# One layer of a hybrid decoder on eight cores: separate buffers for the first pass's input rows, and a second buffer for the samples' convolution copies

## What was changed

The five row blocks of the first pass and the token state each get a buffer and a semaphore of their own, and all six fetches are issued one behind another at the start. `Us4` gets a second buffer and a second semaphore; its copies for pair k2 wait for pair k2-2 in place of pair k2-1. The later passes fetch their rows as before.

```diff
-    U4, Us4 = [four(39168), four(43520)], four(29952)
+    U4, Us4 = [four(39168), four(43520)], [four(29952), four(11520)]
...
+    first_x = [xs[0], xs[1], at(20736, D, F32), at(24832, D, F32), at(28928, D, F32)]
+    state_x_in = at(33024, D, F32)
+    rows_of = lambda p, b: first_x[b] if p == 0 else xs[b % 2]
+    rows_in = lambda p, b: ("dma.x0", "dma.x1", "dma.xu2", "dma.xu3", "dma.xu4")[b] if p == 0 else f"dma.x{b % 2}"
...  # TensorE, the convolution
-                        q.wait_ge(*on("dma.us4", kc // 2))
+                        q.wait_ge(*on(f"dma.us4{kc // 2 % 2}", kc // 2))
...  # ScalarE and VectorE read rows_of(p, b) and wait on rows_in(p, b); VectorE, the token state:
-            q.wait_ge(*on("dma.x0", "sshift"))
+            q.wait_ge(*on("dma.state0", "shift"))
             q.wait_ge(*on("pe.hbT", 0, 4))
-            V.tensor_copy(out=hb[0:16, :], in_=xs[0][0:16, :]).then_inc(*done("dve.hbs"))
+            V.tensor_copy(out=hb[0:16, :], in_=state_x_in[0:16, :]).then_inc(*done("dve.hbs"))
...  # SyncE
+        def norm_first():
+            for b in range(nblk(0)):
+                E.dma_start(out=first_x[b][0:rows(b), :], in_=xsrc(0, b)).then_inc(*done(rows_in(0, b), "norm", 0, b, by=16))
+            E.dma_start(out=state_x_in[0:16, :], in_=sshift[:, :]).then_inc(*done("dma.state0", "shift", by=16))
+            q.wait_ge(*on("dve.h32", 0))
+            E.dma_start(out=shift_s[:, :], in_=junk[3:64:4, :]).then_inc(*done("dma.shift", 0, by=16))
...  # SyncE, the convolution's copies in the first pass
-                    if k2 >= 1:
-                        q.wait_ge(*on("pe.conv", p, 2 * k2 - 1))
+                    if k2 >= 2:
+                        q.wait_ge(*on("pe.conv", p, 2 * k2 - 3))
                     for cq in range(2):
                         for j in range(2):
-                            E.dma_start(out=Us4[64 * j:64 * j + 64, :, cq, 0:544], ...)
+                            E.dma_start(out=Us4[k2 % 2][64 * j:64 * j + 64, :, cq, 0:544], ...)
...
-        norm(0)
+        norm_first()
```

More of the change, by code:

```diff
@@ L799, in conv @@
                             for cq in range(2):
-                                m = P.matmul(s4(psb[k][cq * 64:cq * 64 + 64, 0:64]), lhsT=Dt[kc % 3][:, g * 2 + cq, :], rhs=Us4[:, kc % 2, cq, :].rearrange("p (s c) -> p s c", c=34)[:, :, 2 * g:2 * g + 4], start=(g == 0), stop=(g == 15))
+                                m = P.matmul(s4(psb[k][cq * 64:cq * 64 + 64, 0:64]), lhsT=Dt[kc % 3][:, g * 2 + cq, :], rhs=Us4[kc // 2 % 2][:, kc % 2, cq, :].rearrange("p (s c) -> p s c", c=34)[:, :, 2 * g:2 * g + 4], start=(g == 0), stop=(g == 15))
                     m.then_inc(*done("pe.conv", p, kc))
@@ L1086, in norm_block @@
         def norm_block(p, b):
-            r, xi, c = rows(b), b % 2, 50 + 2 * b
-            q.wait_ge(*on(f"dma.x{xi}", "norm", p, b))
-            A.activation(out=junk[0:r, :], in_=xs[xi][0:r, :], func=AF.Square, accum_out=st[0:r, c:c + 1]).then_inc(*done("act.row:ssq", p, b))
+            r, c = rows(b), 50 + 2 * b
+            q.wait_ge(*on(rows_in(p, b), "norm", p, b))
+            A.activation(out=junk[0:r, :], in_=rows_of(p, b)[0:r, :], func=AF.Square, accum_out=st[0:r, c:c + 1]).then_inc(*done("act.row:ssq", p, b))
             rms(r, st[0:r, c:c + 1], None, st[0:r, c + 1:c + 2], ("act.row:ssq", p, b), ("norm", p, b))
@@ L1424, in norm_block @@
             if b == 4 or (p == LASTP and b == 3):
-                V.scalar_tensor_tensor(out=junk[0:r, :], in0=xs[xi][0:r, :], scalar=st[0:r, c + 1:c + 2], in1=gain[0][0:r, :], op0=ALU.mult, op1=ALU.mult).then_inc(*done("dve.h32", p))
-            V.scalar_tensor_tensor(out=hb[0:r, :], in0=xs[xi][0:r, :], scalar=st[0:r, c + 1:c + 2], in1=gain[0][0:r, :], op0=ALU.mult, op1=ALU.mult).then_inc(*done("dve.hb", p, b))
+                V.scalar_tensor_tensor(out=junk[0:r, :], in0=rows_of(p, b)[0:r, :], scalar=st[0:r, c + 1:c + 2], in1=gain[0][0:r, :], op0=ALU.mult, op1=ALU.mult).then_inc(*done("dve.h32", p))
+            V.scalar_tensor_tensor(out=hb[0:r, :], in0=rows_of(p, b)[0:r, :], scalar=st[0:r, c + 1:c + 2], in1=gain[0][0:r, :], op0=ALU.mult, op1=ALU.mult).then_inc(*done("dve.hb", p, b))
         def norm_first():
@@ L1779, in norm @@
                     q.wait_ge(*on("dve.hb", p, b - 2))
-                elif p > 0:
+                else:
                     q.wait_ge(*on("pool.X1", p - 1, b))
                 E.dma_start(out=xs[xi][0:r, :], in_=xsrc(p, b)).then_inc(*done(f"dma.x{xi}", "norm", p, b, by=16))
[L1783 to L1786, removed]
+                if p == LASTP and b == 3:
                     q.wait_ge(*on("dve.h32", p))
                     E.dma_start(out=shift_p[0:1, :], in_=junk[127:128, :]).then_inc(*done("dma.shift", 1, by=16))
-            if p == 0:
-                q.wait_ge(*on("dve.hb", 0, 4))
-                E.dma_start(out=xs[0][0:16, :], in_=sshift[:, :]).then_inc(*done("dma.x0", "sshift", by=16))
         def states():
@@ L1826, in conv @@
                     q.wait_ge(*on("dve.u", p, 2 * k2 + 1, 1, 0))
-                    if k2 >= 1:
-                        q.wait_ge(*on("pe.conv", p, 2 * k2 - 1))
+                    if k2 >= 2:
+                        q.wait_ge(*on("pe.conv", p, 2 * k2 - 3))
                     for cq in range(2):
                         for j in range(2):
-                            E.dma_start(out=Us4[64 * j:64 * j + 64, :, cq, 0:544], in_=uexs[64 * cq:64 * cq + 64, ks, j:j + 544]).then_inc(*done("dma.us4", k2, by=16))
+                            E.dma_start(out=Us4[k2 % 2][64 * j:64 * j + 64, :, cq, 0:544], in_=uexs[64 * cq:64 * cq + 64, ks, j:j + 544]).then_inc(*done(f"dma.us4{k2 % 2}", k2, by=16))
         gain_load(0, 0, 0)
-        norm(0)
+        norm_first()
         for p in range(NPASS):
```

## The program it belongs to

```python
h = rms_norm(x, pre_mix_g)                     # rows of 1024, prompts and samples
proj = h @ w_in                                # GLU, r, k, v, small projections, two gates
u = u_val * sigmoid(u_gate)
ext = concatenate([conv_buf, u], axis=1)       # the last 30 rows, then the new ones
c = depthwise_conv(ext, conv_w) + conv_b       # width 31
o_a = silu(layer_norm(c)) @ w_conv_out
p_prev0 = state_shift @ w_in[:, i0:i1]         # a sample's token before its first
p_prev = concatenate([p_prev0, p_rw[:, :-1]])  # "token state" below is state_shift
...                                            # RWKV-7 recurrence with matrix state -> o_b
x = x + rms_norm((gate_a * o_a + gate_b * o_b) @ w_out)
x = x + rms_norm(relu(rms_norm(x) @ w_ff_up)**2 @ w_ff_down)
```

## The kernel as it stood

| | before |
|---|---|
| time, median of 3 runs | 2232.92 us (2229.55 to 2234.31) |
| time of the profiled execution | 2227.68 us |
| its span (slowest core) | 2226.6 us; all cores 2204.1 to 2226.6 us |
| TensorE, ScalarE, VectorE busy | 77%, 45%, 45% of the span |
| chain that ended last | TensorE 54%, VectorE 13%, ScalarE 11%, issue 10%, DMA 8% |
| DMA engines' mean busy share, 0 to 15, 15 to 33, 33 to 45 us | 0.82, 1.03, 0.11 |
| the same in the first pass's convolution, 432 to 445, 445 to 460, 460 to 472, 472 to 485 us | 0.74, 0.58, 0.70, 0.84 |
| granted clock of TensorE in those four stretches, share of full speed | 0.88, 0.77, 0.72, 1.00 |
| a tap matrix, issue to landing, median | 7.5 us |

### One profiled run, no edit

The page is one execution under the profiler, slowest core; times in us unless marked ns, Lnnn a source line. Parts: engine busy times, 40 slices in busy tenths (PEclk is TensorE's granted clock), DMA queues, the critical chain, the costliest instruction groups (busy, mean ns, idle before and its releaser), DMA issues.

```text
span 2226.6 us, 54191 instructions; the slowest of 8 cores (2204.1 to 2226.6 us)
## 1 busy us (share of the span) xinstructions
PE 1725.3 (77%) x21400; PEld 925.7 (42%) x21400; DVE 1004.6 (45%) x1485; ACT 1009.7 (45%) x2134; POOL 485.6 (22%) x579
## 2 busy tenths in 40 slices
PE   2857776489799767789699767879699767769698
PEld 1336653244344335534244335533344245524243
DVE  2685515324422864435342864434342865325331
ACT  3856533334424745544343745444334745435331
POOL 1451141014100431113200431113110421111300
PEclk9879988689899989989799979989799979989899
DMA  5340158577685532186696432276696333175585
GB/s 117 65 79 4 30 98 157 112 158 137 132 147 110 102 58 46 36 154 127 136 168 145 98 58 50 41 145 133 133 175 139 73 58 60 35 161 116 109 147 118
DMA packets 89702, 232.04 MB, mean 104 GB/s; under 512 B 40112, under 2 KB 54448, under 8 KB 74063
## 3 DMA queue, kind: packets, MB, share of 16 engines
q0 software_dynamic: 33840, 171.39, 44.9%
q1 hardware_dynamic: 55615, 57.18, 9.1%
HBM read 375.26 MB, written 15.27 MB: 175 GB/s over the span
## 4 chain that ended last, share of the span: by engine, by line
PE 54%; DVE 13%; ACT 11%; issue 10%; DMA 8%; POOL 2%; SPq 1%; DVEq 0%; ACTq 0%; POOLq 0%
PE psall L472 16%; PE psall L836 11%; PE psall L860 10%; DMA SH<-xu 4%; PE psall L794 3%; PE psall L549 2%; PE psall L569 2%; PE psall L520 2%; DMA wball<-w_wide 2%; PE psall L819 1%; DVE SH L1302 1%; DVE SH L1506 1%; DMA xu<-x_p 1%; DVE SH L1313 1%; DVE SH L1317 1%
## 5 line engine op out<-in xcount | busy, mean ns | idle before, releaser
L472 PE MATMUL psall<-hT,wball 128*128 128x512 bf16 (+2 forms) x2320 | 479.2, 365 | 3.2 <-issue 1.5
L472 PEld LDWEIGHTS psall<-hT,wball 128*128 128x128 bf16 x2320 | 202.9, 103 | 242.1 <-issue 61.8
L836 PE MATMUL psall<-SH 128*128 128x512 bf16 (+1 forms) x1280 | 239.7, 350 | 5.5 <-ACT SH L1190 5.5
L860 PE MATMUL psall<-SH 128*128 128x512 bf16 (+1 forms) x1088 | 237.5, 379 | 0.0
L1347 DVE TENSOR_TENSOR SH<-psall,SH 128x512 bf16<-128x512 f32 x161 | 106.7, 688 | 196.2 <-ACT SH L987 181.4
L836 PEld LDWEIGHTS psall<-SH 128*128 128x128 bf16 x1280 | 109.7, 100 | 131.0 <-issue 17.5
L860 PEld LDWEIGHTS psall<-SH 128*128 128x128 bf16 (+1 forms) x1088 | 105.9, 98 | 130.2 <-issue 5.9
L1514 DVE TENSOR_TENSOR SH<-psall,SH 128x512 bf16<-128x512 f32 (+1 forms) x160 | 91.7, 595 | 132.3 <-ACT SH L1203 132.3
L794 PE MATMUL psall<-SH 128*64 128x512 bf16 x1024 | 132.9, 418 | 21.9 <-DMA SH<-xu 21.9
L1203 ACT ACTIVATE SH<-psall 128x512 f32<-128x512 f32 (+1 forms) x160 | 80.1, 521 | 141.2 <-PE psall L836 139.2
L990 ACT CAST SH<-psall 128x512 bf16<-128x512 f32 x161 | 96.0, 603 | 72.7 <-PE psall L549 72.7
(11 more groups left out here) (220 smaller groups left out, 3054.0 us busy)
## 6 DMA issues: line engine op xcount, KB each, us to landing
SH<-w_wide POOLq DMA_DIRECT2D x64, 1024.0 KB, 11.5
wball<-w_wide POOLq DMA_DIRECT2D x56, 1024.0 KB, 9.8
wball<-w_narrow POOLq DMA_DIRECT2D x52, 512.0 KB, 10.0
SH<-taps POOLq DMA_DIRECT2D x32, 512.0 KB, 7.5
xu<-x_p SPq DMA_DIRECT2D x24, 512.0 KB, 7.5
SH<-xu SPq DMA_DIRECT2D x64, 135.5 KB, 6.7
gain<-gains SPq DMA_DIRECT2D x16, 512.0 KB, 6.5
y_p<-SH SPq DMA_DIRECT2D x16, 512.0 KB, 2.7
```

What stands on the lines that cost most here:

```text
L472: m = P.matmul(psb[bs[si]][:, 0:c1 - c0], lhsT=w[:, k, oc * 128:(oc + 1) * 128], rhs=rhs[:, k, c0:c1], start=(k == 0), stop=(k == nk - 1))
L836: m = P.matmul(psb[k][:, 0:c1 - c0], lhsT=w[:, kc, oc * 128:(oc + 1) * 128], rhs=h2T[:, kc, c0:c1], start=(kc == 0), stop=(kc == KC - 1))
L860: m = P.matmul(psb[ks[b]][0:r, :], lhsT=aT[:, fg * 8 + f, b * 128:b * 128 + r], rhs=w[:, f, :], start=(fg == 0 and f == 0), stop=(fg == 3 ...
```

## Forecast, written ahead of the run

Transfers holding TensorE back at two places on the first pass's path, its start and its convolution, were taken as the bound. 11.5 + 11 + 1 = 23.5 us off gave 2209 us, range 2200 to 2219 us.

## On the chip

Faster: a run takes 0.98% less time than it did.

The changed kernel takes 2212.47 us in the median of 4 runs (2206.66 to 2294.46 us) against 2233.61 us for the kernel before beside it. One die was disturbed in the run of 2294.46 us; comparisons leave such runs out. The ratio is 0.9902 with a 95% interval of 0.9882 to 0.9922, some 21 to 22 us faster.

The account below looks back on a forecast made before the run.

Parts of the forecast that it names:

- The start: Before the first projection: it starts near 32.1 us, 12 us earlier; 11.5 us counted, as earlier rows push weights later.
- The way to no gain that was named: First weights arrive as late as rows did, convolution's wait passes to tap matrices and prompt's copies; near 2232 us (within 0.2%: 0.03).
- The convolution's first wait: First pass's convolution: TensorE's first wait for the samples' copies, 5.00 us, stays because those copies follow the history.
- The other waits for the samples' copies: First pass's convolution: waits of 6.53 and 5.70 us, 12.2 us from the single buffer; 11 us off with two.
- 1 us for a granted clock that falls less: First pass's convolution: the granted clock falls less in the gaps, worth 1 us.
- the 12 us: First pass's convolution, whole gain forecast: 11 us off the samples' copy waits plus 1 us for the granted clock.

## Review

### Why the prediction was right

The main cause: the change takes waits for transfers off the first pass's path at two places, 12.7 us at the start (11.6 us of them are left when the convolution starts) and 10.6 us in the convolution, and both gains reach the first pass's end because everything behind them is ordered by dependencies. Mean of the eight cores, the first pass ended 22.1 us earlier; the time fell from 2233.61 to 2212.47 us, and 2209 us had been forecast, with a range of 2200 to 2219 us.

- *The start: the first projection at 32.1 us in place of 44.26 us, since blocks follow at VectorE's pace; 11.5 us counted.* Right. It starts at 30.7 us (43.4 us before, means), and with the row buffers as the only change at 30.5 us; 11.6 us of this are left when the convolution starts. The pace was 2.55 to 2.78 us a block on core 0, close to the 2.55 us taken, but it is not VectorE's own: VectorE works on a block for 1.28 us, and the rest is the chain through ScalarE and TensorE. Why the old fetches were long was not said in full: with the first weights held back a row block took 3.1 to 3.8 us in place of 13.2 to 14.9 us. What the change does is put all rows ahead of those weights: the four narrow weights then land later (the last at 34.95 us on core 0, before 33.47 us), but still before they are needed.
- *The way to no gain that was named, that full DMA engines deliver the first weights as late as the rows came before.* It did not happen: the first projection's weights landed at 24.74 us on core 0 (19.79 us before) and the projection began at 31.29 us, when ScalarE had copied the last rows.
- *The convolution's first wait stays, since those copies follow the history.* Right: 4.67 us after, 5.00 us before on core 0.
- *The other waits for the samples' copies: 11 us off.* Right for that wait, which falls from 17.1 to 6.3 us in the mean. What was left out is a new wait of 3.3 us in the mean, 2.0 us for tap matrices and 1.3 us for the prompt's copies. The prediction had named tap matrices and copies as a way to no gain, but not where most of that comes from: SyncE issues in order, and once it no longer stops for the samples' copies it asks for the 1,664 KB copy of the samples' convolution history 28.5 to 38.0 us earlier (28.5 us on core 2, of which 7.7 us is the stage's earlier start), in the middle of the convolution. With that copy, and the four small stores ahead of it, held back until after the last tile no core waited for a tap matrix, and the convolution took 49.4 us in place of 52.4 us. The waits for the prompt's copies come from the history copy in part at most: the one of 4.67 us on core 7 ended at 434.88 us, before that core asked for the history at 439.4 us, and no run shows its cause.
- *1 us for a granted clock that falls less.* Too small. TensorE's busy time in the convolution fell from 45.1 to 41.9 us, by 3.2 us, for the same matmuls. Before, on core 0, 32 prompt matmuls took 3.65 us at a granted clock of 1.00, and 5.44 us at 0.66 behind a wait of 5.00 us. The sum (samples' waits, new waits, matmuls), -10.8 + 3.3 - 3.2 = -10.7 us, came close to the 12 us by luck: two errors of opposite sign.

With the row buffers alone the first pass ended 11.5 us earlier, with the second copy buffer alone 8.3 us, with both 22.1 us. That the alone values add up to 19.8 us is within what the new waits differ by from core to core (0 to 8.7 us). This split is read from one execution of each kernel; the time of the slowest core does not show it (2210.79 to 2218.55 us with the row buffers alone, 2206.66 to 2216.42 us with both).

On core 2 the last tap matrix, on GpSimd's queue, took 15.7 us beside SyncE's history copy, and 8.3 us with that copy held back. This agrees with the Trainium skill, "DMA: Bandwidth & Descriptors", section "Queues, rings and completion order": each DMA engine takes turns between the queues that have work, packet by packet. The turns themselves no run here shows.

What stays open is the end: the mean span fell by 20.1 us, 2 us less than the first pass gave. The later passes, which the change doesn't touch, differ between cores by more than that (1496 to 1512 us before, 1499 to 1519 us after), and no run here tells what becomes of it.

### What to carry to other kernels

When a wait that holds back an engine's queue of requests is removed, list what stands behind it in that queue and when it will now be asked for: a large store may land on a smaller transfer that is on the path. Read a long fetch by its company first: 512 KB of rows took 3.3 us with no weights ahead of them and 13.2 us with them. A wait before matmuls can cost more than itself: behind one of 5.00 us the next 32 prompt matmuls took 5.44 us in place of 3.65 us, at a granted clock of 0.66.

### What was not expected of the hardware

A fetch of 64 KB (16 rows) took 2.02 us on DMA engines that were nearly idle (0.11 busy from 33 to 45 us), and 6.35 to 7.60 us on the eight cores when weights on another queue were under way: here the company counted for more than the size. And without any change of its work, the summed busy time of the convolution's matmuls fell by 3.2 us of 45.1 us, as the granted clock fell less.
